# The first norm of a decoder trunk: order of the loads, and squares folded on VectorE

**Trace summary.** The page is one execution under the profiler, slowest core; times in us unless marked ns, Lnnn a source line. Parts: engine busy times, 40 slices in busy tenths (PEclk is TensorE's granted clock), DMA queues, the critical chain, the costliest instruction groups (busy, mean ns, idle before and its releaser), DMA issues.

```text
span 3462.6 us, 60070 instructions; the slowest of 8 cores (3448.1 to 3462.6 us)
## 1 busy us (share of the span) xinstructions
PE 3356.2 (97%) x24208; PEld 2181.0 (63%) x24208; DVE 1029.0 (30%) x1864; ACT 795.7 (23%) x1853; POOL 456.7 (13%) x543
## 2 busy tenths in 40 slices
PE   7999999999999999999999999997799999999997
PEld 5667777777776555666666666664466666666664
DVE  2533222222334524222222222345342222222223
ACT  2442132110111543123111110114431132010103
POOL 0220030011012221012001110211120020000003
PEclk9999999999999999999999999998999999999998
DMA  8878798788899766577556666687775655656553
GB/s 174 142 134 152 120 180 125 126 148 153 133 166 183 134 122 138 106 138 146 98 108 124 126 123 119 135 170 128 161 154 116 136 117 105 119 101 122 101 119 92
DMA packets 83712, 458.40 MB, mean 132 GB/s; under 512 B 8080, under 2 KB 40464, under 8 KB 62096
## 3 DMA queue, kind: packets, MB, share of 16 engines
q0 software_dynamic: 30912, 355.68, 59.5%
q1 hardware_dynamic: 52528, 98.88, 10.7%
HBM read 786.53 MB, written 29.39 MB: 236 GB/s over the span
## 4 chain that ended last, share of the span: by engine, by line
PE 90%; DMA 3%; DVE 2%; issue 1%; ACT 1%; POOL 1%; SPq 1%; DVEq 0%; ACTq 0%; POOLq 0%
PE ps L933 59%; PE ps L753 20%; PE ps L915 3%; PE ps L906 3%; PE ps L803 1%; DMA yT<-R 1%; DMA MIX<-xm 1%; DMA MIX<-sscr 1%; PE ps L791 1%; DMA uscr<-R 1%; PE ps L826 1%; POOL AT L1454 1%; DVE R L1365 0%; SPq L1522 0%; DVE R L1373 0%
## 5 line engine op out<-in xcount | busy, mean ns | idle before, releaser
L933 PE MATMUL ps<-N,w 128*128 128x320 bf16 (+2 forms) x6144 | 919.6, 313 | 0.0
L753 PE MATMUL ps<-N,w 128*128 128x384 bf16 (+3 forms) x5568 | 867.6, 316 | 2.1 <-ACT GT L1105 2.1
L933 PEld LDWEIGHTS ps<-N,w 128*128 128x128 bf16 x6144 | 601.2, 98 | 317.4 <-issue 2.0
L753 PEld LDWEIGHTS ps<-N,w 128*128 128x128 bf16 x5568 | 541.0, 98 | 301.2 <-issue 14.1
L933 PE MATMUL ps<-MIX,w 128*128 128x320 bf16 (+2 forms) x4608 | 688.8, 313 | 0.0
L933 PEld LDWEIGHTS ps<-MIX,w 128*128 128x128 bf16 x4608 | 450.9, 98 | 236.5
L933 PE MATMUL ps<-GT,w 128*128 128x320 bf16 (+2 forms) x3072 | 459.4, 313 | 0.0
L933 PEld LDWEIGHTS ps<-GT,w 128*128 128x128 bf16 x3072 | 300.6, 98 | 157.9 <-issue 0.2
L1347 DVE SCALAR_TENSOR_TENSOR ring<-ps,TMP 128x320 f32<-128x320 f32 (+2 forms) x384 | 200.1, 523 | 668.5 <-PE ps L933 665.7
L1355 DVE TENSOR_TENSOR R<-ps,R 128x320 f32<-128x320 f32 (+2 forms) x384 | 200.9, 524 | 663.3 <-PE ps L933 663.2
L1383 POOL DMA_DIRECT2D w<-w_all x165 | 90.4, 548 | 2125.6 <-PE ps L933 1292.3
(11 more groups left out here) (132 smaller groups left out, 1605.1 us busy)
## 6 DMA issues: line engine op xcount, KB each, us to landing
w<-w_all POOLq DMA_DIRECT2D x165, 2048.0 KB, 16.1
AT<-xm SPq DMA_DIRECT2D x32, 384.0 KB, 13.3
AT<-xm SPq DMA_DIRECT2D x32, 352.0 KB, 9.0
MIX<-uscr SPq DMA_DIRECT2D x64, 167.0 KB, 5.3
MIX<-uscr SPq DMA_DIRECT2D x32, 199.0 KB, 7.0
yT<-R SPq DMA_DIRECT2D x8, 768.0 KB, 27.8
yT<-R SPq DMA_DIRECT2D x8, 640.0 KB, 17.0
yT<-R SPq DMA_DIRECT2D x7, 704.0 KB, 3.6
```

Of the source, the lines that this page charges most:

```text
L753: ins = e.matmul(out=out, lhsT=w[:, kc, m * 128:(m + 1) * 128], rhs=G.nT[:, kc, lo:lo + n], start=(kc == 0), stop=(kc == 15))
L933: ins = e.matmul(out=ps[it.b][:, 0:n], lhsT=wsl[it.i % 3][:, kc, mm_ * 128:mm_ * 128 + 128], rhs=rhs, start=(kc == 0), stop=(kc == 15))
```

**Timings so far.**

| | before |
|---|---|
| median of 3 runs | 3474.29 us |
| the three runs | 3465.34, 3474.29, 4019.58 us |
| the profiled execution: its time | 3464.16 us |
| its span (slowest core) | 3462.6 us |
| spans of the 8 cores | 3448.1 to 3462.6 us |
| TensorE busy | 3356.2 us, 97% of the span |
| VectorE busy | 1029.0 us, 30% |
| ScalarE busy | 795.7 us, 23% |
| mean share of the 16 DMA engines, first three slices of 40 | 0.8, 0.8, 0.7 |

**Reference program.**

```python
def _rmsnorm(x, g):
    y = x * lax.rsqrt(jnp.mean(x * x, axis=-1, keepdims=True) + EPS)
    return y * g

n = _rmsnorm(hp, norm1_g)              # D_MODEL = 2048 features of each token
p = n @ w_in                           # q, k, v, u and the gates, columns of one projection
q, k, v, u, gl = jnp.split(p, ...)
...
hp = _finish(hp, ya, yc, g, w_attn_o, w_out, norm2_g, w_up, w_down)
```

**Patch.** Loads: x of the first group comes from a second input `xq`, in which the host has laid out each quarter contiguously (6 KB for each partition in place of four pieces of 1.5 KB). The loads of the weights begin when the second quarter of half 1 has landed (before: the third of half 0), and slab 0 comes in two transfers, k's columns first, then v's; the host lays out this block so. Slab 1 is asked for when k's part has landed (before: when slab 0 and all of x had).

Norm: VectorE adds the four tiles of a squared quarter (768 columns onto 768, then 384 onto 384), and TensorE sums one tile a quarter instead of four. The work on half 1's squares is put between the rows of half 0.

```diff
         def norm_first(G):
             put("xs_load", G)
-            for x in range(2):
-                b, free = take("d", AC, "rs", G.g, x)
-                put("xs_sq", G, c=x, b=b, free=free)
-                put("rstd1", G, c=x, b=b)
-                for k in range(16):
+            banks = [take("d", AC, "rs", G.g, x) for x in range(2)]
+
+            def quarter(x, j):
+                put("xs_sq", G, c=x, m=j, b=banks[x][0], free=banks[x][1])
+
+            def rows(x, j):
+                for k in range(4 * j, 4 * j + 4):
                     put("xs_row", G, c=x, m=k)
+            for j in range(4):
+                quarter(0, j)
+            quarter(1, 0)
+            put("rstd1", G, c=0, b=banks[0][0])
+            quarter(1, 1)
+            rows(0, 0)
+            quarter(1, 2)
+            rows(0, 1)
+            quarter(1, 3)
+            rows(0, 2)
+            rows(0, 3)
+            put("rstd1", G, c=1, b=banks[1][0])
+            for j in range(4):
+                rows(1, j)
...
 (TensorE)
-                    for j in range(4):
-                        pe.wait_ge(*AC.of("xsq0", x, j))
-                        for k in range(4):
-                            o = (x * 4 + j) * 1536 + 384 * k
-                            ins = e.matmul(out=ps[it.b][:, 0:384], lhsT=onesD[:, :], rhs=r2f[:, o:o + 384],
-                                           start=(j == 0 and k == 0), stop=(j == 3 and k == 3))
+                    pe.wait_ge(*VE.of("xf", x, j))
+                    ins = e.matmul(out=ps[it.b][:, 0:384], lhsT=onesD[:, :], rhs=r2f[:, o:o + 384], start=(j == 0), stop=(j == 3))
...
                 elif kind == "k":
                     c0, n = G.th[it.c]
-                    from_n(it, ps[it.b][:, 0:n], c0, n, it.m)
+                    freed(it.free)
+                    if it.i == 0:
+                        pe.wait_ge(*L_wk.of("k"))
+                    else:
+                        landed(it)
+                    for kc in range(16):
+                        normed(G, kc, c0, n)
+                        ins = e.matmul(out=ps[it.b][:, 0:n], lhsT=wkv[it.i % 3][:, 0, kc, it.m * 128:(it.m + 1) * 128],
+                                       rhs=G.nT[:, kc, c0:c0 + n], start=(kc == 0), stop=(kc == 15))
...
 (VectorE)
+                elif kind == "xs_sq":
+                    x, j = it.c, it.m
+                    o = (x * 4 + j) * 1536
+                    ve.wait_ge(*AC.of("xsq0", x, j))
+                    e.tensor_tensor(out=r2f[:, o:o + 768], in0=r2f[:, o:o + 768], in1=r2f[:, o + 768:o + 1536],
+                                    op=ALU.add).then_inc(*VE.out("xf0", x, j))
+                    ve.wait_ge(*VE.of("xf0", x, j))
+                    e.tensor_tensor(out=r2f[:, o:o + 384], in0=r2f[:, o:o + 384], in1=r2f[:, o + 384:o + 768],
+                                    op=ALU.add).then_inc(*VE.out("xf", x, j))
...
 (GpSimd, whose queue issues the loads of the weights)
                 if kind == "xs_load":
-                    po.wait_ge(*L_xs[0][2].of("xs"))
-                    load(0)
-                    po.wait_ge(*L_xs[1][3].of("xs"))
-                    po.wait_ge(*L_w[0].of("slab", 0))
+                    po.wait_ge(*L_xs[1][1].of("xs"))
+                    e.dma_start(out=wsl[0][:, 0:8, :], in_=w_all[slabs[0], :, 0:8, :]).then_inc(*L_wk.out("k"))
+                    e.dma_start(out=wsl[0][:, 8:16, :], in_=w_all[slabs[0], :, 8:16, :]).then_inc(*L_w[0].out("slab", 0))
+                    po.wait_ge(*L_wk.of("k"))
                     load(1)
...
 (SyncE)
-                            e.dma_start(out=G.quad(x, j).rearrange("p (k c) -> p k c", k=4),
-                                        in_=xm[4 * j:4 * j + 4, :, lo:lo + 384].rearrange("k p c -> p k c")
-                                        ).then_inc(*L_xs[x][j].out("xs"))
+                            e.dma_start(out=G.quad(x, j), in_=xq[x, j]).then_inc(*L_xs[x][j].out("xs"))
```

More of the change, by code:

```diff
@@ L140, in build @@
         xm = din("xm", [16, 128, 128 + NTOK])
+        xq = din("xq", [2, 4, 128, 1536])
         ck = din("ck", [16, 128, 256])
@@ L191, in build @@
         vs8 = sb("vs8", [128, 8, 256], BF16)
+        wkv = [w[:, :, :].rearrange("p k c -> p (k c)").rearrange("p (h k c) -> p h k c", h=2, k=16) for w in wsl]
         ps = [es.enter_context(nc.psum_tensor(f"ps{i}", [128, 512], F32)) for i in range(8)]
@@ L202, in build @@
         L_w = [done(f"land_w{i}", 16) for i in range(3)]
+        L_wk = done("land_wk", 16)
         L_xs = [[done(f"land_xs{x}{j}", 16) for j in range(4)] for x in range(2)]
@@ L759, in tensor @@
                 if kind == "xs_sq":
-                    x = it.c
+                    x, j = it.c, it.m
+                    o = (x * 4 + j) * 1536
                     freed(it.free)
                     pe.wait_ge(*VE.of("ones"))
-                    for j in range(4):
-                        pe.wait_ge(*AC.of("xsq0", x, j))
-                        for k in range(4):
-                            o = (x * 4 + j) * 1536 + 384 * k
-                            ins = e.matmul(out=ps[it.b][:, 0:384], lhsT=onesD[:, :], rhs=r2f[:, o:o + 384],
-                                           start=(j == 0 and k == 0), stop=(j == 3 and k == 3))
-                    ins.then_inc(*MM.out("rs", G.g, x))
+                    pe.wait_ge(*VE.of("xf", x, j))
+                    ins = e.matmul(out=ps[it.b][:, 0:384], lhsT=onesD[:, :], rhs=r2f[:, o:o + 384], start=(j == 0), stop=(j == 3))
+                    if j == 3:
+                        ins.then_inc(*MM.out("rs", G.g, x))
                 elif kind == "xa_sum":
@@ L780, in tensor @@
                     c0, n = G.th[it.c]
-                    from_n(it, ps[it.b][:, 0:n], c0, n, it.m)
+                    freed(it.free)
[7 more added lines that the diff above has]
+                                       rhs=G.nT[:, kc, c0:c0 + n], start=(kc == 0), stop=(kc == 15))
+                    ins.then_inc(*MM.out("k", G.g, 0, it.m, it.c))
                 elif kind in ("q", "gate"):
@@ L791, in tensor @@
                         ins = e.matmul(out=ps[it.b][0:w, 0:256], lhsT=G.nT[:, kc, t0:t0 + w],
-                                       rhs=wsl[it.i % 3][:, kc, 256:512], start=(kc == 0), stop=(kc == 15))
+                                       rhs=wkv[it.i % 3][:, 1, kc, :], start=(kc == 0), stop=(kc == 15))
                     ins.then_inc(*MM.out("v", G.g, 0, it.m, 0))
@@ L950, in scalar @@
                 if kind == "xs_sq":
[L951 to L955, removed]
+                    x, j = it.c, it.m
+                    o = (x * 4 + j) * 1536
+                    act.wait_ge(*L_xs[x][j].of("xs"))
+                    e.activation(out=r2f[:, o:o + 1536], in_=G.quad(x, j), func=AF.Square).then_inc(*AC.out("xsq0", x, j))
                 elif kind == "rstd1":
@@ L1473, in sync @@
                         for j in range(4):
-                            lo = G.off + 128 - G.HL + 384 * x
-                            e.dma_start(out=G.quad(x, j).rearrange("p (k c) -> p k c", k=4),
-                                        in_=xm[4 * j:4 * j + 4, :, lo:lo + 384].rearrange("k p c -> p k c")
-                                        ).then_inc(*L_xs[x][j].out("xs"))
+                            e.dma_start(out=G.quad(x, j), in_=xq[x, j]).then_inc(*L_xs[x][j].out("xs"))
                 elif kind == "xa":
@@ L1558, in sync @@
                                 in_=G.h[:, m:m + k, c0:c0 + n]).then_inc(*L_y[j].out("y", G.g))
-            for by in [L_vec, L_msk, L_ub, L_kc, L_vc, L_vs8] + L_w + L_us + L_ss + L_wd + L_X + L_xr + L_xa + L_o + L_y:
+            for by in [L_vec, L_msk, L_wk, L_ub, L_kc, L_vc, L_vs8] + L_w + L_us + L_ss + L_wd + L_X + L_xr + L_xa + L_o + L_y:
                 sp.wait_ge(*by.all())
@@ L1572, in build @@
                 it.G.ya_by[it.u[2], it.u[1]] = AC if it.flag else VE
-        every = [MM, AC, VE, PO, L_vec, L_msk, L_ub, L_kc, L_vc, L_vs8] + L_w + L_xs[0] + L_xs[1] + L_xa + L_us + L_ss
+        every = [MM, AC, VE, PO, L_vec, L_msk, L_wk, L_ub, L_kc, L_vc, L_vs8] + L_w + L_xs[0] + L_xs[1] + L_xa + L_us + L_ss
         every += L_wd + L_X + L_xr + L_y + L_o
@@ L1654, in _prep_inputs @@
     w_all = np.stack([w.reshape(16, 128, 512).transpose(1, 0, 2) for w in blocks])
+    w_all[2] = blocks[2].reshape(16, 128, 2, 256).transpose(1, 2, 0, 3).reshape(128, 16, 512)
     common = dict(ident=ident, wdx=wdx, vecs=vecs, w_all=w_all)
@@ L1665, in _prep_inputs @@
         xm = np.ascontiguousarray(np.concatenate([xpc, xsc], axis=0).T.reshape(16, 128, 128 + NTOK))
+        xq = xm[:, :, 0:768].reshape(4, 4, 128, 2, 384).transpose(3, 0, 2, 1, 4).reshape(2, 4, 128, 1536)
         mkc = mk.copy()
@@ L1673, in _prep_inputs @@
         d.update(
-            xm=xm, ck=np.ascontiguousarray(ck),
+            xm=xm, xq=np.ascontiguousarray(xq), ck=np.ascontiguousarray(ck),
             kcf=np.ascontiguousarray(ck.reshape(16, 128, 2, 128).transpose(3, 2, 0, 1)),
```

**Predicted.** TensorE was taken to set the end once k starts, with VectorE pacing the norm before it; k and v ending near 60.5 us, 6 us earlier than 66.68, gave 3464 us, about 6 under the undisturbed runs, range 3449 to 3479.

**Effect.** Run time stayed within half a per cent, down by 0.3%.

The changed kernel takes 3456.09 us (median), the kernel before, in the runs beside it, 3467.9 us. The ratio is 0.997, 95% interval 0.9957 to 0.9984: by the means (3457.5 against 3467.7 us) 10.2 us faster.

The account below looks back on a forecast made before the run.

Parts of the forecast that it names:

- x's second half had come only at 34.14 us, behind the first slab: Loads at kernel start: interleaving, now removed, let x's second half arrive behind the slab's 2 MB; no separate gain given.
- the removed sums: TensorE ahead of k: 28 of 32 sum matmuls removed; its second sum, 10.19 us, stood directly ahead of k.
- TensorE sets the end behind this stretch: After the first 67 us: TensorE runs without a gap from k, so an earlier start ends earlier by as much.
- the clock may take one or two microseconds back: TensorE in the 30s of us: granted clock of 0.67 after little work may take back one or two us.
- VectorE sets the pace to a last row near 50 us: First norm: 32 rows 17.3 us, three folds 4.8, reciprocal 2.55 after first row near 25; before about 57.9.
- The sum: TensorE's k and v, both halves: ends near 43, 49, 55 and 60.5 us, 6 us earlier than 66.68.
- v's part and slab 1 would land in time: Weight loads: v's half of the slab and the next slab must land by 44 and 60 us, just possible.

**Why the prediction came out right, and too small.**

The forecast was 3464 us, 6 us faster, within 3449 to 3479. Measured were 3456.09 us, 10 us faster. That range also holds the kernel before (3467.9 us), so the time alone says little of the reasoning; it is judged by the first 67 us. They are measured by the start of ua, the first products of slab 1, which TensorE begins when it is done with k and v.

**The main cause is that x of the first group lands ahead of the weights.** The prediction named this (x's second half had come only at 34.14 us, behind the first slab), beside the removed sums, and gave it no term of its own. With the weights asked for six microseconds later (21.3 instead of 15.1 us), the norm of half 1 (the second 384 tokens) no longer waits for x until 39 us, and TensorE starts k at 34.4 instead of 45.3 us (means of the cores). Putting only the loads back where they had been, with all else kept, put ua back to 65.1 us (57.0 with the change, on the same cores) and the time to 1.0002 of before. Changing only the place of the loads in the kernel before gave 4.7 us of the 9.3; the rest hangs on k's part of slab 0 coming first: with all else as in the change, but slab 0 in one transfer, k waited for it to 38.4 us and ua came 4.3 us later than in the changed kernel. With the loads as in the change, but no fold and the work on the norm in its old order, ua still started 8.6 us ahead of the kernel before.

**That TensorE sets the end behind this stretch, so that what starts earlier ends earlier:** right. ua starts 9.3 us earlier, and the kernel is 10.2 us faster.

**That the removed sums count (28 of 32 were named, it is 24), 10.19 us of them directly ahead of k:** this is the step that failed. In the kernel before, half of these 10.19 us did hold k: the last square ended at 40.4 us, and the sums ran on until k began at 45.8. But once x lands early, all 32 sums run in time in which TensorE has little else to do: with them back on TensorE they ended at 33.4 to 35.1 us, while k's weights landed at 31.0 to 34.3. So k started at 34.0 us (34.4 with the fold, in which VectorE adds four squared tiles into one) and ua 1.6 us earlier than in the changed kernel. The fold is the one part that costs: each of its last sums waits for VectorE, TensorE has only one sum of 1.62 us in each 3.6, its clock is low when k comes, and k's first 32 products take 6.98 us instead of 5.37 (core 5 against core 4 without the fold).

**That the clock may take one or two microseconds back:** right: the time from the start of k to ua grew from 20.9 to 22.6 us, 1.7 us.

**That VectorE sets the pace to a last row near 50 us:** nearly right, it was 48.5. VectorE also set the start of k, whose last sum waited 2.03 us for a fold. And with the k of the second half starting at 46.7 us and reading its last row at about 49.1 (an estimate: 15 products of 0.16 us on), little was left to gain on TensorE before the rows would have held it.

**The sum, with k and v of the first half ending at 43 and 49 us, those of the second at 55 and 60.5:** the mis-sized term. With k's 5.36 us of before, an end at 43 means a start near 37.6; k started at 34.68, about 3 us sooner, its products at half rate took back 1.6, and v began behind it at 41.50. The steps behind it were set at some 6 us each, though in the profile before a step starts 5.2 us after the one ahead of it: v, k and v started at 41.50, 46.74 and 51.94, and ua at 57.18. So 1.5 us of the error of 3.3 lie ahead of the end of the first k, 1.8 in the three steps.

**That v's part and slab 1 would land in time:** right. v starts at 41.50 with no gap behind k, and slab 1 was there at 52.9 us, 4.3 us ahead of its need.

What stays open: what x's contiguous quarters bring by themselves was not tried, nor slab 0 in two transfers alone. ScalarE's last two squares of half 0 start 2.3 us apart in the changed kernel and 2.7 before (means of the cores; 2.0 to 3.2 in either), which suggests a small part and does not show it. The changed kernel with only the loads in their old place is 1.3 us ahead of the kernel before at ua, for all the rest together, with what the clock took already off.

**What to carry to other kernels.**

At the start of a kernel, put what the first serial chain needs ahead of the large loads that only its end needs, and split the first of those loads by what is used first: here these two, with x in whole quarters, were worth 8.6 of 9.3 us. Before moving work off an engine because it stands ahead of the critical step, ask whether that work could run earlier, in time in which the engine only waits for data, and what the engine's clock will be without it. A gain of 10 us in 3460 is read more safely from the start of the next stage on all cores than from a handful of times.

**What the runs showed of the hardware.**

Taking work off TensorE made its next products slower: with sums of 1.62 us and 2 us of idle time between them it went into k at half rate, one product of 384 columns each 0.32 us, where the same products behind 23 us of unbroken sums took 0.16. A single wait did it too: in the kernel before with only the loads moved, k stood 3.06 us behind 32 unbroken records of sums on one core, waiting for its weights, and its first 32 products took 6.81 us; on two others, where that wait was 0.42 and 0.50 us, they took 5.36. Around the same pause of 2.1 us between two runs of sums, the granted clock of a stretch of 10 us was 0.84 on one core and 1.00 on another, in the same execution, worth 1.7 us on 32 records of sums. And in the changed kernel the column of the granted clock read 1.00 from 20 to 40 us on seven of eight cores, though the 32 products took 6.36 to 7.71 us on all eight, and on core 5 their spacing shows the half rate.
